# Reordering the router and dispatch stretch of a two-layer trunk: row transposes, stores, weight loads and sums of squares

## What was changed

Buffers move: `XG` (the input of the turned rows) goes over the upper half of raw buffer 1 and buffers 2 and 3, and `HTM` goes where `XG` was, off the buffers `msplit` 2 and 3 and `mraw` 4. The weight loads from the second on wait for all rows to be turned, where those from the third on waited for all stores. The turns of the shift rows move ahead of the logits' second half and of their sums; rows of x are turned earlier, rank matrices and gate rows interleaved with them. `owners_ready` comes after the list of tokens. The sums of squares of the former unit come after the gated add in all three norms between parts. The first tile's `act_turn` comes right after its `up` pieces, two pieces earlier than before.

```diff
-            at[FIRST_UNIT["gate", i + 1] + (2 if i == 0 else 0)] = i
+            at[FIRST_UNIT["gate", i + 1]] = i
...
-        XG = at("XG", [P, KC, TOK], OFF_R + 20480)
+        XG = at("XG", [P, KC, TOK], OFF_RAW + 12288)
...
-        HTM = at("HTM", [P, NT, D_MODEL], OFF_H + 12288)
+        HTM = at("HTM", [P, NT, D_MODEL], OFF_R + 20480)
...
-                    elif n == 2:
-                        sp.wait_ge(S["h_rows_stored"], 16 * NT)
+                    elif n == 1:
+                        sp.wait_ge(S["h_rows_turned"], NT)
...
+            shift_out(0)
             x_gained(6)
             act.wait_ge(S["x_mean"], 4)
             A.activation(XROOT[:, :], XMEAN[:, :], ACT.Sqrt).then_inc(S["x_root"], 1)
             x_gained(7)
-            shift_out(0)
             shift_out(1)
+            for t in range(2):
+                rows_out(t, XTM[:, t, :])
             act.wait_ge(S["top_ready"], 1)
             A.activation(GT[:, :, 1:2], GT[:, :, 0:1], ACT.Exp).then_inc(S["top_exp"], 1)
+            rows_out(2, XTM[:, 2, :])
             h_rows_store(0)
-            for t in range(3):
+            for t in range(3, NT):
                 rows_out(t, XTM[:, t, :])
-            for t in range(1, NT):
-                h_rows_store(t)
+            h_rows_store(1)
+            h_rows_store(2)
+            rows_out(NT, GROW[:, 0, :])
+            h_rows_store(3)
+            rows_out(NT + 1, GROW[:, 1, :])
+            h_rows_store(4)
...
-            rows_out(3, XTM[:, 3, :])
             piece_hi(0)
-            rows_out(4, XTM[:, 4, :])
-            for v in range(2):
-                rows_out(NT + v, GROW[:, v, :])
             piece_hi(1)
...
+            h_rows_out(1)
+            dve.wait_ge(S["inverse_ready"], 1)
+            V.tensor_copy(TOKI[:, :], PS[:, 1, 64:64 + MT]).then_inc(S["tokens_ready"], 1)
             ch.then(V.tensor_tensor(ET[:, :, :], CUM[:, :].unsqueeze(1).broadcast_to([P, MT, EXPERTS]),
                                     TIO[:, :].unsqueeze(2).broadcast_to([P, MT, EXPERTS]), ALU.is_le))
             ch.then(V.tensor_reduce(ETF[:, :], ET[:, :, :], op=ALU.add, axis=AX.X))
             V.tensor_scalar(ETI[:, :], ETF[:, :], float(EXPERTS - 1), None, ALU.min).then_inc(S["owners_ready"], 1)
-            h_rows_out(1)
-            dve.wait_ge(S["inverse_ready"], 1)
-            V.tensor_copy(TOKI[:, :], PS[:, 1, 64:64 + MT]).then_inc(S["tokens_ready"], 1)
...
-                            if j:
-                                for c in range(2):
-                                    x_acc(2 * l + 1, 2 * j - 2 + c)
                             dve.wait_ge(S["unit_used"], u + 1)
                             gated_add(l, M_GATE1, u, 2 * j)
                             if l == 0 or j < 2:
                                 split_lo(u + 2)
                             if l and j == 1:
                                 router_strips()
+                            if j:
+                                for c in range(2):
+                                    x_acc(2 * l + 1, 2 * j - 2 + c)
...
-            T.matmul(PS[:, 0, P:2 * P], ones[:, :], TRI[:, :], start=True, stop=True)
-            T.matmul(PS[:, 0, 2 * P:2 * P + NT], TRI[:, :], ones[:, 0:NT], start=True, stop=False)
-            T.matmul(PS[:, 0, 2 * P:2 * P + NT], ones[:, :], iota8[:, 0:NT], start=False, stop=True)
+            columns_turn(0, M_SHIFT2, 0).then_inc(S["shift_turned"], 1)
             pe.wait_ge(set_free[(u + 3) % 2], products_before(u + 3, (u + 3) % 2) + 1)
             logits(1).then_inc(S["logits_raw"], 1)
             x_sum(3)
+            columns_turn(6, M_SHIFT2, 1).then_inc(S["shift_turned"], 1)
             pe.wait_ge(S["logits_out"], 1)
+            pe.wait_ge(S["shift_out"], 1)
...
-            for v in range(2):
-                columns_turn(4 + 2 * v, M_SHIFT2, v).then_inc(S["shift_turned"], 1)
             h_rows_turn(0)
+            h_rows_turn(1)
+            rows_turn(0)
+            rows_turn(1)
...
-            h_rows_turn(1)
-            rows_turn(0)
+            rows_turn(2)
             h_rows_turn(2)
-            rows_turn(1)
-            rows_turn(2)
+            rows_turn(3)
+            rows_turn(4)
...
             h_rows_turn(3)
+            rows_turn(NT)
             h_rows_turn(4)
-            for g in range(3, NT + 2):
-                rows_turn(g)
+            rows_turn(NT + 1)
```

More of the change, by code:

```diff
@@ L347, in trunk_program @@
         PSF = PS[:, :, :].rearrange("p b n -> p (b n)")
-        XSUM = [PS[:, 0, HALF:HALF + NT]] * 3 + [PS[:, 1, HALF:HALF + NT]]
+        XSUM = [PS[:, 0, HALF:HALF + NT]] * 3 + [PS[:, 4, HALF:HALF + NT]]
         XRSTD = [PS[:, 4, 0:CTX], PS[:, 5, 0:LAT]]
@@ L858, in mixer_act @@
                 if l == 1 and k == 4:
-                    act.wait_ge(S["tables_ready"], 4)
+                    act.wait_ge(S["split_lo"], base + U_FFN)
                     for kc in range(6):
@@ L904, in shift_out @@
                 act.wait_ge(S["shift_turned"], v + 1)
-                A.copy(SHROW[:, v, :].rearrange("p (b n) -> p b n", b=2), row_banks(4 + 2 * v)).then_inc(S["shift_out"], 1)
+                A.copy(SHROW[:, v, :].rearrange("p (b n) -> p b n", b=2), row_banks((0, 6)[v])).then_inc(S["shift_out"], 1)
             def h_rows_store(t):
@@ L1281, in moe_dve @@
             dve.wait_ge(S["logits_ready"], 1)
-            ch.then(V.tensor_tensor(LG[:, :, :], PS[:, 2, 0:NT * EXPERTS].rearrange("p (t e) -> p t e", e=EXPERTS),
+            ch.then(V.tensor_tensor(LG[:, :, :], PS[:, 1, 0:NT * EXPERTS].rearrange("p (t e) -> p t e", e=EXPERTS),
                                     XROOT[:, :].unsqueeze(2).broadcast_to([P, NT, EXPERTS]), ALU.mult))
-            shifts = PS[:, 2, NT * EXPERTS:(NT + 2) * EXPERTS].rearrange("p (v e) -> p v e", v=2)
+            shifts = PS[:, 1, NT * EXPERTS:(NT + 2) * EXPERTS].rearrange("p (v e) -> p v e", v=2)
             V.tensor_tensor(LG[:, 0:1, :], LG[:, 0:1, :], shifts[:, 0:1, :], ALU.add)
@@ L1452, in round_ @@
                     else:
-                        if last and k > 2 * pairs:
-                            for c in range(2):
-                                x_acc(2 * l + 2, 2 * (k - 2 * pairs) - 2 + c)
                         dve.wait_ge(S["unit_used"], u0 + k + 1 + d_u)
@@ L1459, in round_ @@
                         split_lo(u0 + k + 2, r)
+                    if last and k > 2 * pairs:
+                        for c in range(2):
+                            x_acc(2 * l + 2, 2 * (k - 2 * pairs) - 2 + c)
                     n = 2 * (u0 + k - base - U_FFN)
@@ L1938, in rows_turn @@
                 if g == 0:
-                    pe.wait_ge(S["mask_ready"], 1)
+                    pe.wait_ge(S["logits_out"], 1)
                 else:
@@ L1949, in h_rows_turn @@
             def h_rows_turn(t):
-                if t < 2:
+                if t == 0:
                     pe.wait_ge(S["xg_ready"], KC)
-                    pe.wait_ge(S["shift_out"], t + 1)
+                    pe.wait_ge(S["x_mean"], 4)
+                elif t == 1:
+                    pe.wait_ge(S["shift_out"], 2)
                 else:
@@ L1975, in moe_pe @@
             x_sum(3)
+            columns_turn(6, M_SHIFT2, 1).then_inc(S["shift_turned"], 1)
             pe.wait_ge(S["logits_out"], 1)
+            pe.wait_ge(S["shift_out"], 1)
             for t in range(NT):
-                T.matmul(PS[:, 2, t * EXPERTS:(t + 1) * EXPERTS], LST[:, t * P:(t + 1) * P], SUMS[:, :], start=True, stop=True)
+                T.matmul(PS[:, 1, t * EXPERTS:(t + 1) * EXPERTS], LST[:, t * P:(t + 1) * P], SUMS[:, :], start=True, stop=True)
             for v in range(2):
-                ins = T.matmul(PS[:, 2, (NT + v) * EXPERTS:(NT + v + 1) * EXPERTS],
+                ins = T.matmul(PS[:, 1, (NT + v) * EXPERTS:(NT + v + 1) * EXPERTS],
                                LST[:, TOK + v:TOK + v + 1].broadcast_to([P, P]), SUMS[:, :], start=True, stop=True)
             ins.then_inc(S["logits_ready"], 1)
-            for v in range(2):
-                columns_turn(4 + 2 * v, M_SHIFT2, v).then_inc(S["shift_turned"], 1)
             h_rows_turn(0)
+            h_rows_turn(1)
+            rows_turn(0)
+            rows_turn(1)
             pe.wait_ge(S["mask_ready"], 1)
@@ L1991, in moe_pe @@
                      stop=True)
-            T.matmul(PS[:, 0, 64:64 + EXPERTS], ones[:, :], MC[:, NT, :], start=True, stop=True).then_inc(
+            T.matmul(PS[:, 0, 64:64 + EXPERTS], ones[:, :], MC[:, NT, :], start=True, stop=True)
+            T.matmul(PS[:, 0, P:2 * P], ones[:, :], TRI[:, :], start=True, stop=True)
+            T.matmul(PS[:, 0, 2 * P:2 * P + NT], TRI[:, :], ones[:, 0:NT], start=True, stop=False)
+            T.matmul(PS[:, 0, 2 * P:2 * P + NT], ones[:, :], iota8[:, 0:NT], start=False, stop=True).then_inc(
                 S["rank_ready"], 1)
-            h_rows_turn(1)
-            rows_turn(0)
+            rows_turn(2)
             h_rows_turn(2)
-            rows_turn(1)
-            rows_turn(2)
```

(2 more changed lines are left out.)

## The computation

```python
def rmsnorm(x, g):
    xf = x.astype(F32)
    y = xf * lax.rsqrt(jnp.mean(xf * xf, axis=-1, keepdims=True) + EPS)
    return (y * g.astype(F32)).astype(x.dtype)

def moe_ffn(x, router_w, wg, wu, wd):
    B, T, D = x.shape
    xt = x.reshape(B * T, D)
    logits = (xt @ router_w).astype(F32)
    topv, topi = lax.top_k(logits, TOP_K)
    gates = jax.nn.softmax(topv, axis=-1)
    combine = jnp.sum(jax.nn.one_hot(topi, N_EXPERTS, dtype=F32) * gates[..., None], axis=1).astype(x.dtype)
    out = jnp.zeros_like(xt)
    for e in range(N_EXPERTS):
        out = out + combine[:, e:e + 1] * swiglu(xt, wg[e], wu[e], wd[e])
    return out.reshape(B, T, D)

def trunk_layer(x, mod, lw, lam, l_init, ffn, ctx):
    shift1, scale1, gate1, shift2, scale2, gate2 = jnp.split(mod, 6, axis=-1)
    h = rmsnorm(x, lw['norm_mix']) * (1 + scale1) + shift1
    y, state = token_mixer(h, lw, lam, l_init, ctx)
    x = x + gate1 * y
    h = rmsnorm(x, lw['norm_ffn']) * (1 + scale2) + shift2
    x = x + gate2 * ffn(h)
    return x, state
```

## Where the time went without the edit

| what | us |
|---|---|
| time, median of 3 runs | 2070.77 |
| the profiled execution's time | 2070.77 |
| its span | 2069.0 |
| TensorE busy | 1898.3 (92%) |
| VectorE busy | 1395.4 (67%) |
| ScalarE busy | 1026.8 (50%) |
| TensorE busy in 1403 to 1453 (granted clock 0.79) | 34.74 of 50 |
| TensorE busy in 1560 to 1700 (granted clock 1.00) | 140.00 of 140 |

### One profiled run, no edit

The page is one execution under the profiler, slowest core; times in us unless marked ns, Lnnn a source line. Parts: engine busy times, 40 slices in busy tenths (PEclk is TensorE's granted clock), DMA queues, the critical chain, the costliest instruction groups (busy, mean ns, idle before and its releaser), DMA issues.

```text
span 2069.0 us, 28655 instructions
## 1 busy us (share of the span) xinstructions
PE 1898.3 (92%) x11308; PEld 1720.6 (83%) x11308; DVE 1395.4 (67%) x1956; ACT 1026.8 (50%) x1375; POOL 306.6 (15%) x483
## 2 busy tenths in 40 slices
PE   5989889897999999997998789897999999999994
PEld 3987778797999999997988678696788888888883
DVE  5376784435666566545474885534898989898887
ACT  4225686424211121123135686624777777777772
POOL 0083440000000000000073541000000000000002
PEclk9999799798999999998999799998999999999997
DMA  9225200022444444422112000004999999999995
GB/s 335 69 77 207 84 1 1 21 82 71 163 144 149 157 142 144 146 82 73 53 59 80 1 1 1 1 2 159 370 389 405 394 397 396 395 395 400 378 395 221
DMA packets 111734, 364.11 MB, mean 176 GB/s; under 512 B 7264, under 2 KB 65024, under 8 KB 85232
## 3 DMA queue, kind: packets, MB, share of 16 engines
q1 hardware_dynamic: 94448, 303.50, 39.1%
q0 software_dynamic: 12832, 46.27, 6.6%
q10 hardware_dynamic: 4320, 12.49, 1.5%
HBM read 347.13 MB, written 15.11 MB: 175 GB/s over the span
## 4 chain that ended last, share of the span: by engine, by line
PE 77%; DVE 11%; ACT 5%; DMA 3%; issue 3%; POOL 1%; SPq 0%; POOLq 0%; DVEq 0%; ACTq 0%
PE PS L2110 32%; PE PS L2051 25%; PE PS L2090 6%; PE PS L1767 5%; PE PS L1883 4%; PE PS L1855 3%; ACT E L830 2%; DVE NM L1209 1%; ACT PT L835 1%; DVE KCn L1169 1%; DMA araw<-in_w_ada_head 1%; DVE E L1220 1%; DVE SS L1152 1%; DVE split L1487 1%; DMA raw<-in_w_ada_head 1%
## 5 line engine op out<-in xcount | busy, mean ns | idle before, releaser
L2110 PE MATMUL PS<-H,split 128*128 128x320 f32 x2688 | 401.5, 312 | 9.8 <-DVE H L1687 8.0
L2110 PEld LDWEIGHTS PS<-H,split 128*128 128x128 f32 x2688 | 399.5, 190 | 12.1 <-issue 10.2
L1011 ACT CAST split<-raw 128x2048 fp32r<-128x2048 f32 (+2 forms) x64 | 112.8, 1762 | 282.0 <-PE PS L2110 243.2
L1487 DVE TENSOR_TENSOR split<-raw,split 128x2048 fp32r<-128x2048 f32 (+2 forms) x64 | 138.0, 2161 | 127.7 <-ACT split L1011 127.5
L1403 DVE TENSOR_TENSOR msplit<-raw,msplit 128x2048 fp32r<-128x2048 f32 x82 | 187.9, 2292 | 32.5 <-ACT msplit L966 32.4
L1403 DVE TENSOR_TENSOR split<-raw,split 128x2048 fp32r<-128x2048 f32 x82 | 186.8, 2290 | 18.3 <-ACT split L966 18.2
L2051 PE MATMUL PS<-split,HT 128*128 128x512 f32 x816 | 195.4, 395 | 2.4 <-DVE HT L1382 2.4
L2051 PE MATMUL PS<-msplit,HT 128*128 128x512 f32 x816 | 190.7, 389 | 0.0
L966 ACT CAST msplit<-raw 128x2048 fp32r<-128x2048 f32 x82 | 156.9, 1915 | 64.4 <-PE PS L2051 62.7
L1767 PE MATMUL PS<-split,H 128*128 128x384 f32 (+1 forms) x960 | 170.4, 339 | 14.0 <-DVE split L1487 10.7
L1767 PEld LDWEIGHTS PS<-split,H 128*128 128x128 f32 x960 | 168.5, 194 | 15.7 <-DVE split L1487 11.9
(11 more groups left out here) (327 smaller groups left out, 2869.7 us busy)
## 6 DMA issues: line engine op xcount, KB each, us to landing
raw<-in_moe_w_gate SPq DMA_DIRECT2D x55, 1024.0 KB, 7.2
raw<-in_moe_w_down SPq DMA_DIRECT2D x55, 1024.0 KB, 8.0
raw<-in_moe_w_up SPq DMA_DIRECT2D x54, 1024.0 KB, 7.4
DOTW<-in_w_ada_rows POOLq DMA_DIRECT2D x56, 512.0 KB, 3.9
raw<-in_w_ada_head SPq DMA_DIRECT2D x16, 1024.0 KB, 7.5
mraw<-in_moe_w_up SPq DMA_DIRECT2D x14, 1024.0 KB, 7.1
mraw<-in_moe_w_gate SPq DMA_DIRECT2D x13, 1024.0 KB, 7.8
mraw<-in_moe_w_down SPq DMA_DIRECT2D x13, 1024.0 KB, 8.1
```

The lines of the kernel that those rows point to most:

```text
L1011: A.copy(split[u % 2][:, 0, 0:w], src[:, 0:w]).then_inc(S["split_hi"], 1)
L1487: V.tensor_tensor(split[u % 2][:, 1, 0:w], src[:, 0:w], split[u % 2][:, 0, 0:w].bitcast(f32), ALU.subtract).then_inc(S["split_lo"], 1)
L2110: ins = T.matmul(PS[:, 4 * (u % 2) + 2 * c + hf, 0:HALF], W[:, w, k, c * P:(c + 1) * P], A[:, a, k, hf * HALF:(hf + 1) * HALF], start=(k = ...
```

## Timing with the edit

The edit cost 1.1% of the run time.

The changed kernel takes 2091.97 us (median of 7 runs, 2081.91 to 2097.72) where the kernel before takes 2069.84 us (7 runs beside it, 2057.62 to 2070.91): a ratio of 1.0114, with a 95% interval of 1.0081 to 1.0148. It is slower by about 1.1%, some 23 us.

What follows compares the result with a forecast made beforehand. It took a serial router chain to bound the kernel up to the first expert product, and TensorE after it. Norms 3.5, router stretch 5 and first tile 1.5 us sum to 10, hence 2081 us, range 2066 to 2092.

Steps and rivals of the forecast that it cites:

- the router stretch: Last output projection to first expert product: later top-2 and last store, less 3 us from transfers, make it 5 us longer.
- the first tile's turn of its activation: First expert pieces: the earlier act_turn makes TensorE wait for VectorE's product, about 1.5 us more.
- The norms: Two norms ahead of layer two's feed-forward part: sums now behind the gated add cost about 1.75 us each, 3.5 us.
- The shift turns: Router stretch: two turns, 5.45 us together, ahead of the logits' sums, with later squares delay top-2, ranks and list about 4 us.
- The last store behind a gate row: Router stretch: the last row store now follows a gate row's turn and copy and leaves about 8 us later.
- What the transfers give back: Last row store and gather, 8.14 and 9.23 us: weights issued earlier and partly landed give back 3 us of 17.
- strongest way to the other side: Row stores and gather, 17.4 us, take 5 us each with loads spread out, giving about 2066 us; no chance of its own.
- Weights that come earlier bring next to nothing: Expert pieces: ScalarE's split waits 79.1 us for TensorE and hardly for weights, so earlier weights gain next to nothing.

## Review

### Why the prediction was right in its direction and about half the size

The prediction had the changed kernel 10 us slower, at 2081 us, with a chance of 0.19 for slower by over 1%. It is some 22 us slower, at 2091.97 us; that this still lies within the range, which ended at 2092, is luck. Two terms of its sum failed: the router stretch, taken as 5 us, measured 10.24, and the first tile's turn of its activation, taken as 1.5 us, measured 7.2.

The main cause of the slower time is work moved to the wrong place of VectorE's queue, in two places. The sums of squares behind the gated add cost 10.5 us: with them alone put back, the two norms fell from 17.52 and 17.45 to 15.65 and 15.59 us and the router stretch from 59.51 to 52.77 us (with the third weight load waiting for the stores in both, from 58.82 to 51.80 us). The first tile's `act_turn`, placed right behind its `up` pieces, cost 7.2 us: with it alone put back, the stretch after the first expert product fell from 44.45 to 37.26 us. With both parts put back and the third weight load waiting for the stores again, the router stretch was 51.80 us: so the earlier loads cost 1.0 us of the 52.77, and 2.5 us against the 49.27 before are left to the new order of turns and copies and the moved buffers. These add up to the 21.2 us that the stages of the two traces differ by; of that last kernel's time the ratio to before was 1.0006 (0.9976 to 1.0035).

Point by point:

- **The norms.** The prediction took 1.75 us for each of two norms, 3.5 us, from the duration of the pair of sums. They grew by 1.87 us each, 3.74 us. Right. In the kernel before VectorE did these 1.75 us ahead of a wait for TensorE (8.04 us of it ahead of the dense part), where they were free.
- **The router stretch.** The prediction gave it 5 us: about 4 us of delay of the top-2, 8 us at the last store, and 3 us given back by transfers. It grew by 10.24 us. The last store came 11.5 us later, not 8. The step that failed is that it took the end to wait for the top-2, and TensorE's work in this stretch at the durations of before. The top-2 came 6.0 us later, but the chain that ended last does not pass through it. What the order of the sums did was to change TensorE's clock: between 5.0 and 16.2 us after the projection the granted clock was 0.62 with the sums behind the gated add and 1.00 with them ahead, and 24 transposes took 5.23 against 2.69 us. With the sums alone put back the stretch fell by 6.74 us, where the prediction had them as one part of 4 us. The Trainium skill, in "TensorE: Matmul & The Clock Gate", Part 1, puts it as "the default state is throttled, and activity releases the throttle". The traces agree as far as they go: in the first 5 us behind the projection TensorE was busy for 4.58 us in the changed kernel and 4.52 us in the kernel before, where the clock then fell, and for 5.00 us with the sums put back, where it did not. What made it fall is not shown, and a gap alone does not do it: behind a gap of 0.35 us in the kernel before the clock fell for some 3 us, and through two gaps of 1.10 us in the kernel with the sums put back it stayed at 1.00.
- **The shift turns.** The prediction blamed the two turns, 5.45 us, ahead of the logits' sums. Putting both behind again made the top-2 3.4 us earlier and left the stretch at 59.24 us. They did not set the end: the products that make the list of tokens began no earlier. The last store went out 2.47 us earlier, because the matmuls ahead of it ran at the full clock (a gate row's turn in 1.80 us instead of 3.43), and the transfer took it back.
- **The last store behind a gate row.** The prediction put part of the 8 us here. Issuing both last stores ahead of the gate rows gained 2.94 us at the issue and 0.2 us at the first product, because the store then took 11.24 us instead of 8.41. Why it took longer is not shown; weight loads ran beside it in both kernels.
- **What the transfers give back.** The prediction had 3 us back from 17.4 us. It was 1.3 us by the chains (8.41 and 7.69 us). Its strongest way to the other side, 5 us each for store and gather, did not come: nowhere did a last store take less than 8.0 us, or the first gather less than 6.6 us. "DMA: Bandwidth & Descriptors" in the Trainium skill, section "Queues, rings and completion order", says that each DMA engine round-robins between queue rows packet by packet; with the sums put back the store (ScalarE's queue) took 11.43 us beside SyncE's loads and 8.20 us where the third load waited for it, which agrees. With the sums behind the gated add the same wait made only 0.4 us (8.41 against 8.04).
- **The first tile's turn.** The prediction gave this 1.5 us, the length of VectorE's product and a little more; it measured 7.2 us. This term was mis-sized most, by a factor of almost five: the prediction priced the one product and not what stands in the queues ahead of it. The timeline of the changed kernel shows what stood ahead of the product (start, us, engine, line, operation):

```profile
1478.70 1.90 ACT L973 CAST msplit<-raw 128x2048 fp32r<-128x2048 f32 x1 [0.81 <-PE PS L2058]
...
1482.84 1.21 DVE L1400 TENSOR_TENSOR MACT<-MSG,PS 128x1024 f32<-128x1024 f32 x1
...
1484.11 1.97 PE L2097 MATMUL PS<-ident,MACT 128*128 128x128 f32 x8 [5.50 <-DVE MACT L1400]
```

The last `up` piece frees a split buffer, ScalarE casts into it (1.90 us), and VectorE's queue has that piece's low part (2.3 us) ahead of the product of the activation (1.21 us). TensorE waits for all three: 5.50 us. For the other tiles the `down` pieces of the tile before lie between, and for the first tile the two `gate` pieces did. After the wait the clock had fallen as well: the 8 transposes took 1.97 us instead of 1.09. "TensorE: Matmul & The Clock Gate" in the Trainium skill, under "Architectural detail: the array is 16× 32×32, not 1× 128×128", says that ScalarE's and VectorE's queues are strict FIFO; the trace agrees, since the product's own operands were there before the split ahead of it ran.
- **Weights that come earlier bring next to nothing.** Right: ScalarE waited 80.5 us for TensorE after the change and 79.1 before, and with the third load's wait alone put back the router stretch moved by 0.7 us.

### What to carry to other kernels

Before moving an operation inside an in-order engine's queue, read the idle time behind its old and its new place: 1.74 us of sums were free ahead of a wait of 10.24 us and cost their full length, and more, behind it. Cost a moved wait with everything that stands in the queues between its release and its result, also the work of other buffers, and not with the one instruction that it names. On a chain of small matmuls that TensorE does for other engines, work moved on another engine can change the granted clock (here 1.00 to 0.62 over 11.2 us, and 24 transposes from 2.69 to 5.23 us), so compare mean durations and the granted clock of both traces before adding up. Read from the chain that ended last whether the step whose delay you price is on it at all: the top-2 was not.

### What the runs showed that was not expected

**A second level of time in one stage.** The two levels of every kernel, about 12 us apart, lie at least for the two profiles in the first layer's attention, which the change does not touch. The window from 140 to 410 us, first before, then the changed kernel:

```profile
140.00:410.00 270.00, 239.62 (x1567) 205.91 (x1568) 166.99 (x420) 167.29 (x405) 86.23 (x133) 0.90 0.19 68
```

```profile
140.00:410.00 270.00, 235.51 (x1605) 201.71 (x1606) 174.84 (x433) 174.82 (x417) 89.08 (x136) 0.94 0.19 68
```

Granted clock 0.90 against 0.94, and 242.89 against 231.00 us for the attention. Over all repeats the lower level of before goes with a mean clock of 0.956 to 0.962, and the upper with 0.951 to 0.955. The change does not decide it: of the six variants of the changed kernel three show 0.94 in that window, two 0.90 and one 0.92. What decides between them was not tried.

**Transfers that take an earlier start back.** Three kernels issued the last store 2.5 to 9.3 us earlier than the changed one with the loads free to run beside it; it then took 11.2 to 11.7 us instead of 8.4. Moving an issue moved the landing by 6.2 us in one and by 0.1 and -0.8 us in the others. In these three the first weight load had gone out 3.6 to 4.0 us ahead of the last store, in the changed kernel 6.5 us ahead (1426.50 and 1432.96). Whether that decides was not tried.
